# A hybrid decoder layer on one core: three of eight pairs of k tiles through seven products in two blocks of the last gate projection

**Trace summary.** How to read it: one execution, slowest core, us unless ns; L and a number is a source line. 1 busy time by engine, 2 the same in 40 slices (tenths; PEclk the granted TensorE clock), 3 DMA queues, 4 the chain that set the end, 5 groups by cost and what they waited for, 6 DMA issues and landing times.

```text
span 1307.6 us, 18471 instructions
## 1 busy us (share of the span) xinstructions
PE 1300.2 (99%) x6595; PEld 1073.5 (82%) x6595; DVE 1025.2 (78%) x1381; ACT 705.4 (54%) x937; POOL 56.6 (4%) x71
## 2 busy tenths in 40 slices
PE   9999999999999999999999999999999999999998
PEld 7788888887888887888888888888888888888887
DVE  6578885788586668999988987679888997968554
ACT  6576444543455566655555654445555555555643
POOL 5003000221000000000000000000000000000000
PEclk9999999999999999999999999999999999999999
DMA  8555544455434555665566656565566556556563
GB/s 272 177 177 162 161 146 130 146 149 152 145 119 145 184 170 165 218 213 186 183 208 205 198 189 210 186 212 187 191 206 209 191 178 210 194 178 207 193 201 138
DMA packets 126205, 238.38 MB, mean 182 GB/s; under 512 B 9711, under 2 KB 10786, under 8 KB 126138
## 3 DMA queue, kind: packets, MB, share of 16 engines
q1 hardware_dynamic: 126106, 237.48, 56.9%
q10 hardware_dynamic: 32, 0.01, 0.0%
HBM read 235.36 MB, written 2.10 MB: 182 GB/s over the span
## 4 chain that ended last, share of the span: by engine, by line
PE 97%; DVE 2%; ACT 0%; issue 0%; POOL 0%; DVEq 0%; ACTq 0%; POOLq 0%
PE pair L635 16%; PE pair L637 16%; PE pair L636 16%; PE pair L916 11%; PE pair L917 11%; PE pair L918 11%; PE bg L916 2%; PE bg L917 2%; PE bg L918 2%; PE bg L756 2%; PE bg L826 2%; PE bg L911 1%; PE bg L693 1%; DVE w_lo L1504 1%; PE bg L807 0%; PE bg L668 0%
## 5 line engine op out<-in xcount | busy, mean ns | idle before, releaser
L1504 DVE TENSOR_TENSOR w_lo<-raw,w_hi 128x1024 fp32r<-128x1024 f32 x442 | 533.4, 1222 | 180.9 <-ACT w_hi L1107 179.0
L1107 ACT ACTIVATE w_hi<-raw 128x1024 fp32r<-128x1024 f32 x401 | 419.3, 1056 | 274.9 <-PE pair L637 148.6
L635 PE MATMUL pair<-w_hi,xT_hi 128*128 128x512 f32 x780 | 314.3, 403 | 0.3 <-DVE w_lo L1763 0.2
L637 PE MATMUL pair<-w_hi,xT_lo 128*128 128x512 f32 x780 | 304.8, 391 | 0.0
L636 PE MATMUL pair<-w_lo,xT_hi 128*128 128x512 f32 x780 | 304.2, 390 | 0.0
L637 PEld LDWEIGHTS pair<-w_hi,xT_lo 128*128 128x128 f32 x780 | 146.4, 188 | 31.5
L635 PEld LDWEIGHTS pair<-w_hi,xT_hi 128*128 128x128 f32 x780 | 146.5, 188 | 29.9 <-issue 0.9
L636 PEld LDWEIGHTS pair<-w_lo,xT_hi 128*128 128x128 f32 x780 | 146.8, 188 | 27.3
L1379 ACT ACTIVATE w_hi<-raw 128x1024 fp32r<-128x1024 f32 x41 | 43.6, 1063 | 134.6 <-DVE raw L1830 133.1
L916 PE MATMUL pair<-w_hi,actT_hi 128*128 128x512 f32 x296 | 115.9, 392 | 0.0
L918 PE MATMUL pair<-w_hi,actT_lo 128*128 128x512 f32 x296 | 115.3, 389 | 0.0
(11 more groups left out here) (351 smaller groups left out, 1882.8 us busy)
## 6 DMA issues: line engine op xcount, KB each, us to landing
raw<-in_w_in_dram SPq DMA_DIRECT2D x112, 512.0 KB, 3.7
raw<-in_w_gate_dram SPq DMA_DIRECT2D x88, 512.0 KB, 4.4
raw<-in_w_up_dram SPq DMA_DIRECT2D x88, 512.0 KB, 4.5
raw<-in_w_down_dram SPq DMA_DIRECT2D x88, 512.0 KB, 4.7
raw<-in_w_o_dram SPq DMA_DIRECT2D x32, 512.0 KB, 4.0
raw<-in_w_ple_gate_dram SPq DMA_DIRECT2D x32, 512.0 KB, 4.5
raw<-in_w_ple_proj_dram SPq DMA_DIRECT2D x4, 512.0 KB, 4.2
h<-in_x_dram SPq DMA_DIRECT2D x3, 512.0 KB, 8.1
```

Of the source, the lines that this page charges most:

```text
L635: mm(banks[t][:], hi[:, ts], wh, start=first, stop=False)
L637: m = mm(banks[t][:], lo[:, ts], wh, start=False, stop=last)
L1107: f(w_hi[j % RING][:], raw[j % RING][:], ACT.Copy).then_inc(hi_ready, 1)
L1504: v.tensor_tensor(w_lo[j % RING][:], raw[j % RING][:], w_hi[j % RING][:].bitcast(F32), ALU.subtract).then_inc(lo_ready, 1)
```

**Starting point.**

| | us |
|---|---|
| three runs | 1309.29, 1309.48, 1309.84 |
| the profiled execution | 1309.3 |
| its span (first to last instruction recorded) | 1307.6 |
| PE busy in it | 1300.2 |
| VectorE busy | 1025.2 |
| ACT busy | 705.4 |

**Reference program.**

```
proj = rms_norm(h, attn_norm) @ w_in                       # then the two mixers
h = h + concat(A, B) @ w_o
hn = rms_norm(h, ffn_norm)
h = h + (silu(hn @ w_gate) * (hn @ w_up)) @ w_down
gate = sigmoid(rms_norm(h, ple_norm) @ w_ple_gate)         # 2048 x 2048: the part that is changed
h = h + gate * (p @ w_ple_proj)                            # 256 x 2048
```

**Patch.**

**Seven products.** In the first two of the four blocks the pairs 4, 5 and 6 of eight go through seven products. `PG_SEQ` interleaves the two blocks: G0 to G3 are pairs 0 to 3 of block 0, G4 its pair 7; then G5/G6, G8/G9 and G11/G12 are the mixed pairs, with a unit of block 1 in between (G7, G10); G13 to G15 end block 1. Blocks 2 and 3 (G16 to G31) are as before.

**Prepared groups.** The groups `hB` 4, 5, 6 now take forms (`E_hi`, `E_lo`): ACT makes `xg`, `xT_hi` and, after four forms by VectorE, `E_hi`; VectorE then the two rests. Groups 4 and 5 move from the down projection's last but one unit to P1 and P2, 6 and 7 stay in P3. ACT copies p's result ahead of the groups, not behind.

**Ends.** The second half of the squares, their reduction, POOL's part and ACT's wait for it move from the down projection's end and G4 into G1, G3 and G12. Block 0 ends with PE's G12: ACT copies one product, VectorE makes six sums, ACT two sigmoids behind the split of G15, VectorE's `finish` one unit later; block 1 ends at G15, its `finish` at G17. For G9, G12 and G15 SP waits for the pair's last difference (`t4_ready`) in place of `lo_ready`, and SP's loop is written out.

The diff, cut; `product`, `split_mixed` and `split` are those of before:

```diff
+            late = (U_PP + 1 + g, U_PP + 3)[n - 2] if n > 1 else 0
             at[U_WO + (n + 1) * UPB + (2 if n < 3 else 1 + 2 * g)][g].append(("hA", 2 * n + g))
-            at[(U_DB + FF_B * 8 // KU + 3, U_DB + FF_B * 8 // KU + 5, U_PP - 2, U_PP + 3)[n]][g].append(("hB", 2 * n + g))
+            at[late or U_DB + FF_B * 8 // KU + 3 + 2 * n][g if n != 2 else 0].append(("hB", 2 * n + g))
...
+PG_MIXED = (4, 5, 6)
+PG_PLAIN = [g for g in range(UPB) if g not in PG_MIXED]
+PG_SEQ = ([(0, g) for g in PG_PLAIN] + [(0, PG_MIXED[0]), (1, PG_MIXED[0]), (1, PG_PLAIN[0])]
+          + [(0, PG_MIXED[1]), (1, PG_MIXED[1]), (1, PG_PLAIN[1])]
+          + [(0, PG_MIXED[2]), (1, PG_MIXED[2])] + [(1, g) for g in PG_PLAIN[2:]])
+PG_END = PG_SEQ.index((1, PG_MIXED[-1]))
...
-            with sp.Fori(0, 2) as i:
-                for j in range(2 * UPB):
-                    load(i * (2 * UPB) + (U_PG + j), j, w_pg, KU * (j % UPB), i * (2 * CB) + j // UPB * CB)
+            for j, (side, g) in enumerate(PG_SEQ):
+                if j >= RING and PG_SEQ[j - RING] in [(0, m) for m in PG_MIXED]:
+                    sp.wait_ge(t4_ready, MIX_PG + PG_MIXED.index(PG_SEQ[j - RING][1]) + 1)
+                    fetch(j, w_pg, KU * g, side * CB)
+                else:
+                    load(U_PG + j, j, w_pg, KU * g, side * CB)
+            for j in range(2 * UPB, 4 * UPB):
+                load(U_PG + j, j, w_pg, KU * (j % UPB), j // UPB * CB)
...
-            straight(U_PG, B_PG, 3, UPB, normed)
+            a0, a1 = slice(0, P), slice(P, TOK)
+            pe.wait_ge(pair_free[0], 2 * (B_PG // 2))
+            for j, (side, g) in enumerate(PG_SEQ):
...
+                if not side:
+                    wait_read(pe, ("hB", g))
...
+                    gh, gl = w_hi[j % RING], w_lo[j % RING]
+                    uh, ul = w_hi[(j + 1) % RING], w_lo[(j + 1) % RING]
+                    use(u)
+                    product(bg[0][:], xT_hi[:, k0, a0], xT_lo[:, k0, a0], gh[:, 0, :], gl[:, 0, :], first, last)
+                    product(pair[0][0][:], xT_hi[:, k1, a0], xT_lo[:, k1, a0], gh[:, 1, :], gl[:, 1, :], False,
+                            last).then_inc(unit_used, 1)
+                    use(u + 1)
+                    product(bg[3][:], E_hi[:, q, 0, :], E_lo[:, q, 0, :], uh[:, 0, :], ul[:, 0, :], first, last)
+                    product(pair[1][0][:], E_hi[:, q, 2, :], E_lo[:, q, 2, :], uh[:, 1, :], ul[:, 1, :], first,
+                            False).then_inc(unit_used, 1)
+                    pe.wait_ge(t3_lo_ready, MIX_PG + q + 1)
+                    product(bg[2][:], E_hi[:, q, 3, :], E_lo[:, q, 3, :], t_hi[:, 2, :], t_lo[:, 2, :], first, last)
+                    pe.wait_ge(t24_lo_ready, MIX_PG + q + 1)
+                    product(bg[1][:], E_hi[:, q, 1, :], E_lo[:, q, 1, :], t_hi[:, 0, :], t_lo[:, 0, :], first, last)
+                    product(pair[0][1][:], xT_hi[:, k1, a1], xT_lo[:, k1, a1], t_hi[:, 1, :], t_lo[:, 1, :], False,
+                            last).then_inc(t_used, 1)
+                    continue
...
+                        if step == "hB":
+                            f(xT_hi[:, 2 * b:2 * b + 2, :], xg[:], ACT.Copy).then_inc(x_hi, 2)
+                            act.wait_ge(form_ready, 4 * (c + 1))
+                            f(E_hi[:, q, :, :], F_raw[:], ACT.Copy).then_inc(form_rounded, 1)
+                            return
...
-                    if n0 and jj in (end + 2, len(seq) - 1):
+                    if n0 and (jj == end + 2 or (jj, m) == (len(seq) - 1, 0)):
...
+                side, g = PG_SEQ[u + LEAD - U_PG] if 0 <= u + LEAD - U_PG < 2 * UPB else (0, 0)
+                if side and g in PG_MIXED:
+                    split_mixed(u + LEAD, u + LEAD, MIX_PG + PG_MIXED.index(g) + 1, False)
+                elif u + LEAD < UNITS:
                     split(u + LEAD, u + LEAD)
+                if u < U_PG:
+                    pp_end(u - U_PP)
                 for k in range(2):
                     for s in AT[u][k]:
                         post(*s)
                 if u < U_PG:
-                    pp_end(u - U_PP)
                     continue
-                if u == U_PG + 4:
+                if u == U_PG + 1:
+                    res_squares(3)
+                if u == U_PG + PG_END:
+                    act.wait_ge(t_used, MIX_PG + len(PG_MIXED))
+                    f(act_s[1][:], bg[0][:], ACT.Copy).then_inc(p1_copied, 1)
                     act.wait_ge(h_rstd, 4)
+                    for t in range(NT):
+                        act.wait_ge(gate_sum, 2 * (FF_A + FF_B) + t + 1)
+                        f(gate_s[t][:], gate_s[t][:], ACT.Sigmoid, scale=h_rs[1][:, t:t + 1]).then_inc(pair_free[0], 1)
+                if u == U_PG + 2 * UPB - 1:
+                    for t in range(NT):
+                        act.wait_ge(pair_free[1], 2 * ((B_PG + 1) // 2) + t + 1)
+                        f(act_s[t][:], act_s[t][:], ACT.Sigmoid, scale=h_rs[1][:, t:t + 1]).then_inc(pg_sig, 1)
...
+                        if step == "hB":
+                            v.tensor_tensor(xT_lo[:, 2 * b:2 * b + 2, :], xg[:], xT_hi[:, 2 * b:2 * b + 2, :].bitcast(F32), ALU.subtract)
+                            dve.wait_ge(form_rounded, c + 1)
+                            read_out(s, v.tensor_tensor(E_lo[:, q, :, :], F_raw[:], E_hi[:, q, :, :].bitcast(F32), ALU.subtract))
+                            return
...
-                        if n0 and m:
-                            dve.wait_ge(h_sq, 16)
-                            v.reduce_sum(h_s[1][:], h_ss[1][:], AX_X).then_inc(h_sum, 1)
...
+                if u == U_PG + 3:
+                    dve.wait_ge(h_sq, 16)
+                    v.reduce_sum(h_s[1][:], h_ss[1][:], AX_X).then_inc(h_sum, 1)
+                done = FF_A + FF_B
+                if u == U_PG + PG_END:
+                    dve.wait_ge(p1_copied, done + 4 + 1)
+                    v.tensor_tensor(v_s[:], bg[1][:], act_s[1][:], ALU.add).then_inc(v_ready, 1)
+                    v.tensor_tensor(gate_s[0][:], pair[0][0][:], act_s[1][:], ALU.add).then_inc(gate_sum, 1)
+                    dve.wait_ge(v_ready, 2 * done + 1)
+                    v.tensor_tensor(u_s[:], bg[2][:], v_s[:], ALU.add).then_inc(v_ready, 1)
+                    dve.wait_ge(v_ready, 2 * done + 2)
+                    v.tensor_tensor(gate_s[1][:], pair[0][1][:], u_s[:], ALU.add).then_inc(gate_sum, 1)
+                    v.tensor_tensor(v_s[:], bg[3][:], v_s[:], ALU.add).then_inc(pg_parts, 1)
+                    v.tensor_tensor(u_s[:], bg[3][:], u_s[:], ALU.add).then_inc(pg_parts, 1)
+                if u == U_PG + PG_END + 1:
+                    finish(0, gate_s, pair_free[0], 2 * (B_PG // 2))
+                if u == U_PG + 2 * UPB - 1:
+                    wait_block(dve, u)
+                    dve.wait_ge(pg_parts, 2)
+                    for t, part in ((0, v_s), (1, u_s)):
+                        v.tensor_tensor(act_s[t][:], pair[1][t][:], part[:], ALU.add).then_inc(pair_free[1], 1)
+                if u == U_PG + 2 * UPB + 1:
+                    finish(1, act_s, pg_sig, 0)
```

More of the change, by code:

```diff
@@ new lines, in _ @@
+            a0, a1 = slice(0, P), slice(P, TOK)
+            pe.wait_ge(pair_free[0], 2 * (B_PG // 2))
+            for j, (side, g) in enumerate(PG_SEQ):
+                u = U_PG + j
+                k0, k1 = KU * g, KU * g + 1
+                if not side:
+                    wait_read(pe, ("hB", g))
+                if g in PG_MIXED:
+                    if side:
+                        continue
+                    q = PG_MIXED.index(g)
+                    first, last = q == 0, q == len(PG_MIXED) - 1
+                    if first:
+                        pe.wait_ge(pair_free[1], 2 * ((B_PG + 1) // 2))
+                        for n in PG_MIXED:
+                            wait_read(pe, ("hB", n))
+                    gh, gl = w_hi[j % RING], w_lo[j % RING]
[14 more added lines that the diff above has]
+                            last).then_inc(t_used, 1)
+                    continue
+                use(u)
+                for kk in range(KU):
+                    k = KU * g + kk
+                    wh, wl = w_hi[j % RING][:, kk, :], w_lo[j % RING][:, kk, :]
+                    end = side == 1 and j == len(PG_SEQ) - 1 and kk == KU - 1
+                    o = pair[side]
+                    product(o[0][:], xT_hi[:, k, a0], xT_lo[:, k, a0], wh, wl, not side and k == 0, end)
+                    last = product(o[1][:], xT_hi[:, k, a1], xT_lo[:, k, a1], wh, wl, k == 0, end)
+                    if kk == KU - 1:
+                        last.then_inc(unit_used, 1)
@@ L1135, in post @@
                         act.wait_ge(x1_full, 1)
-                    if step == "hA" and b in MIXED:
-                        if b - 1 in MIXED:
+                    if b in {"hA": MIXED, "hB": PG_MIXED}.get(step, ()):
+                        groups = MIXED if step == "hA" else PG_MIXED
+                        if b - 1 in groups:
```

(15 more changed lines are left out.)

46 lines of the change are left out of this document (20 added, 26 removed).

**Estimate beforehand.** PE was taken as the bound, slowed to ACT's then VectorE's pace from G3 to G17 once lead is gone. Stalls 0.9 + 0.6 + 1.2 + 1.0 = 3.7 less 2.04 saved: +1.7, 1311.2 us; 8-in-10 range 1308.4 to 1312.7.

**After the run.** About level: a run takes 0.13% more time than it did.

The changed kernel takes 1311.62 us (median of 22 runs, 1310.68 to 1312.59), the kernel before 1309.96 beside it (22 runs, 1309.24 to 1310.57). The ratio is 1.0013, with the interval 1.0008 to 1.0019: slower by 1.7 us, and inside the 0.2 % that the prediction called no change. Predicted were 1311.2 and +1.7.

What follows compares the result with a forecast made beforehand.

Steps and rivals of the forecast that it cites:

- nine matmuls: On PE, three pairs times one product times three matmuls go, at 0.2267 each: 2.04 us saved.
- prepared group on ACT: On ACT in P1 to P3, each prepared group takes 2.58 us, VectorE's forms in between included.
- A, G3: At G3, ACT's full queue from P1 on makes the split and VectorE's `w_lo` late: PE stalls 0.9 us.
- B, G6: At G6, the squares of h behind ACT's split of G4 delay the later splits: PE stalls 0.6 us.
- C and D, G9 and G12: VectorE needs 8.04 per pair, PE 7.48; without lead each costs 0.56, with the squares' reduction 1.2 us together.
- E, G17: At G17, a chain from G15's load through sums, sigmoids and `finish`: stall 1.0 us, 0.75 if the load isn't last.
- busy without a gap: Sign of being right: ACT busy without a gap from P1's copies of p to the split of G3.
- P0's start: After the down stage, P0 starts 0.90 us earlier because groups 4 and 5 leave it: at 1203.03.
- All hidden: Rival: the lead holds through the changed stretch, no stalls, net -2.04 us, 1307.4; chance 0.12.
- Halfway: Rival: a prepared group takes 1.9, G3's stall goes, later ones soften, G17's stays; net -0.3, 1309.2; chance 0.15.
- Later still: Rival: loads of G9, G12, G15 land over about 4.3 us after the difference; net +2.6 to +3.5; chance 0.15.
- The port: Rival: POOL blocks VectorE once at G3 by its 0.70 and a small one, 0.9 in the chain: 1312.1; chance 0.02.

Runs made afterwards that it cites:

- second run of the changed kernel: Nothing altered: the changed kernel run again beside the kernel before; median 1311.23 us against 1310.09.
- three edits: Changed kernel with squares back in the down stage, forms rounded behind the next split, block ends one unit later; 1308.28 us against 1310.19 for the kernel before.
- two edits: Changed kernel with squares back in the down stage and forms rounded behind the next split, block ends left; 1308.98 us against 1310.03 for the kernel before.

**Why the prediction was right.**

By its own steps, predicted and in the trace after:

| step | predicted | measured |
|---|---|---|
| nine matmuls | -2.04 | nine fewer, pitch 0.227: -2.04 |
| prepared group on ACT | 2.58 | 2.60 (1211.52 to 1214.12) |
| A, G3 | 0.9 | 0.97 |
| B, G6 | 0.6 | 0.58 |
| C and D, G9 and G12 | 1.2 | 1.21 |
| E, G17 | 1.0 | 0.75 |
| sum | +1.7 | +1.5 by the waits, +1.57 by the ruler, +1.66 median |

That the median comes within 0.05 of the forecast is partly luck: the terms differ by up to 0.25, and the interval of the ratio reaches from +1.0 to +2.5 us. The prediction also had no term for the slower pitches of a PE that starts again, 0.1 at each place; they are in the measured column, and the waits proper are 2.9.

**A to D.** The mechanism is shown for each by taking its cause away: the waits at G3 and G6 go when ACT waits for the forms and rounds them behind the next split, that at G6 alone goes with the squares, and those at G9 and G12 go when the lead is back. So "a pair costs 0.56" was right only as it was put, with no lead left. One sign was put too strongly: ACT was not busy without a gap up to the split of G3, but waited 0.49 for the forms in each of the three groups; the 2.58 has such a wait in it (0.36 in the earlier trace rows).

**E.** The chain ran as written, each step a little sooner. With S = 1248.52, ACT and VectorE of the changed kernel:

```profile
1252.48 1.06 ACT L1163 ACTIVATE w_hi<-raw 128x1024 fp32r<-128x1024 f32 x1 [0.87 <-DMA raw<-in_w_ple_gate_dram]
...
1256.15 1.28 ACT L1557 ACT_TABLE_LOAD   x1 [2.03 <-DVE gate_s L2069]
1257.45 1.34 ACT L1557 ACTIVATE gate_s<-gate_s,h_rs 128x512 f32<-128x512 f32 x2
```
```profile
1248.52 1.22 DVE L1583 TENSOR_TENSOR w_lo<-raw,w_hi 128x1024 fp32r<-128x1024 f32 x1
...
1251.39 3.49 DVE L1583 TENSOR_TENSOR w_lo<-raw,w_hi 128x1024 fp32r<-128x1024 f32 x3
...
1259.77 1.23 DVE L1583 TENSOR_TENSOR w_lo<-raw,w_hi 128x1024 fp32r<-128x1024 f32 x1 [1.17 <-ACT w_hi L1163]
1260.91 0.68 DVE L2049 TENSOR_TENSOR gate_s<-gate_s,pp 128x512 f32<-128x512 f32 x1
...
1263.56 2.35 DVE L1583 TENSOR_TENSOR w_lo<-raw,w_hi 128x1024 fp32r<-128x1024 f32 x2
```

The split of G15 starts at S + 4.0 (put down 4.3), the sigmoids at S + 8.9, `w_lo` of G16 at S + 11.25 and of G17 at S + 15.0 (15.3). The 0.25 is the load, which was there 3.9 us after the difference, not 4.2 to 4.5: VectorE went through the splits of G13 to G15 without a break (the x3 row), so the load was not the last to come, the case put down at 0.75. In the second run of the changed kernel the load took 4.04, and the wait at G17 cost 0.83.

**P0's start.** 1203.03 was put down, 1204.44 is in the trace. The difference arises at the start (from 40 us on ACT's instructions are 1.42 to 1.45 behind those of the kernel before); over all profiled executions of these kernels P0 starts between 1203.07 and 1204.44. The stalls don't depend on it, since both ACT and PE are counted from there.

**The rivals.** "All hidden" was true of the nine matmuls and false of the order: the version with three edits reaches it, 1308.28 with -1.9. "Halfway" needed a prepared group of 1.9, and it took 2.60. "Later still" did not happen. The prediction set its limit at a load about 4.3 after the difference, and for G9 and G12 that was too tight: between a pair's last difference and the next pair's first one the changed kernel has

```profile
1231.74 0.69 DVE L1919 TENSOR_TENSOR t_raw<-raw,t_raw 128x512 f32<-128x512 f32 x1
...
1237.68 0.69 DVE L1913 TENSOR_TENSOR t_raw<-raw 128x512 f32<-128x512 f32 x1
...
1239.86 0.69 DVE L1919 TENSOR_TENSOR t_raw<-raw,t_raw 128x512 f32<-128x512 f32 x1
...
1245.73 0.69 DVE L1913 TENSOR_TENSOR t_raw<-raw 128x512 f32<-128x512 f32 x1
```

5.2 from the end of the one to the start of the other. With the release 1.14 us later that room falls to 4.1 and the loads take 4.3 to 4.5, and the time is +3.7, beyond the rival's range. Of the 2.1 that this adds, 0.6 lies at G9 and G12 and 1.5 behind the load of G15, at G16 and G17: the mechanism is a real one, and G15's load the dearer part of it. The port: VectorE's two splits beside POOL took 2.35 as always, POOL's second operation 1.56 in place of 0.70, as in the earlier trace rows, so POOL lost the time again. In both traces VectorE's split had begun before POOL's first operation (524.10 and 524.27 before, 1235.29 and 1235.47 after). "SBUF — State Buffer", section "Who interferes with whom", of the Trainium skill leaves the loser to issue order; both traces agree with it, and no run here has the other order.

**What to carry to other kernels.**

Where three engines work in step with a fixed lead, look up what stands in each queue ahead of the next unit's work, and count it from the moment the queue stops waiting; busy shares (VectorE at 83 % here) say nothing of it. Here the work that saves matmuls at the price of a fuller helper engine paid only as long as there was lead to pay from. What helped: put what was hidden elsewhere back there, let a waiting instruction stand behind the next split, and keep chains of several engines off the split's queue. To measure effects of 1 us in runs that scatter by 1.5, take the distance between two instructions around the changed stretch in the profiles; it is still one execution, so hold it against the median.

**What was not expected of the hardware.**

Where an engine waited for a load of 512 KB, it had it 3.9 to 4.1 us after the pair's last difference (G15 in the changed kernel, with two edits and with three), and 4.3 to 5.0 after the second unit's `w_lo` (G9, G12, G15 with the loads later); the cause isn't settled. POOL's two operations of two elements took 1.09 and 1.56 us beside VectorE's splits in the changed kernel, 2.22 and 1.15 in the version with three edits, and 0.20 and 0.70 in the kernel before, where VectorE was idle when they began.
